# Wider opening buffers, padded halo rows, bias by matmul, 64-row attention and reordered norms in a two-layer fp32 trunk on 8 cores

## The edit

What it does, part by part:

- **Buffers.** Units 4 to 6 go to three additional raw buffers that lie over `HS`; `U_MORE` is one unit earlier. SP waits for the split bias before it issues unit 4.
- **Loads.** Gains, layer-norm rows and spatial weights are laid out in memory as they are stored in SBUF (no broadcast reads, no 256-byte pieces). The spatial weights go to a staging tile, and POOL copies them into place. Only one row of the first gain is loaded, and PE spreads it over 128 rows by a matmul with ones. ACT issues the first bias loads.
- **Bias by matmul.** `add_bias` is now two 512-column matmuls a slab on PE; Gelu reads PSUM directly. DVE and POOL bias adds are gone. Layer norm is wholly on DVE.
- **Padded halo.** `u_halo` gets 64 zero rows, and the halo transposes have the own ones' shape.
- **Norms.** `normed` becomes `gained` (h times gain, no row factor) for own rows at norms 1 to 3, and the halo at norm 1; the factor `h_rstd` is applied at Silu and at the product with `up`, at V and in the rotary table. Residual and gain alternate by halves. The squares of h come after the splits on ACT. At norm 1 halo matmuls are put between the own transposes, and PE's order changes.
- **Attention.** Queries in 2 groups of 8 heads, scores in 64x128 pieces of 64 queries, the mask as a 1-row matmul into PSUM ahead of the scores, exponential straight from PSUM, no halo parts; fewer dummy transposes.

```diff
-        if i < U_MORE: return i % NR, i // NR + 1
+        elif i < NR + NR_FIRST:
+            r = NR + NR_MORE + i - NR
...
+                if i == 4:
+                    sp.wait_ge(b_ready, N_V)
+                    load_bias(sp, 1)
...
-            sp.dma_start(h_halo[:, :], x_halo).then_inc(x_loaded["h"], 16)
+            sp.dma_start(g_pre[0:1, :], gains[0, 0:1]).then_inc(g_row_loaded, 16)
             sp.dma_start(h_own[:, :], x_own).then_inc(x_loaded["o"], 16)
-            gain(g_pre, 0, g_pre_loaded)
+            sp.dma_start(h_halo[:, :], x_halo).then_inc(x_loaded["h"], 16)
...
+            def add_bias(c):
+                pe.wait_ge(b_ones_set, 2)
+                pe.wait_ge(b_ready, c + 1)
+                row = b_sum[:, c % N_V * BANK:(c % N_V + 1) * BANK]
+                nc.tensor.matmul(ps[:, 2 + c % 2, :], b_ones[:, HALO:HALO + P], row, start=False, stop=False)
+                nc.tensor.matmul(ps[:, c % 2, :], b_ones[:, 0:P], row, start=False, stop=False)
...
-                        mm = nc.tensor.transpose(dst[:, P:TOK], u_halo[r][:, i * P:(i + 1) * P], ident[0:HALO, 0:HALO])
+                        mm = nc.tensor.transpose(dst[:, P:2 * P], u_pad[r][:, i * P:(i + 1) * P], ident[:, :])
...
+            def mask_rows(j, g):
+                row = slice(g * HEAD, g * HEAD + 1)
+                nc.tensor.matmul(ps[:, SCORES[j] + g, :], mask_t[row, 0:P], mask_t[row, P:P + BANK], start=True, stop=False)
+            def scores(j):
+                for i in range(4):
+                    for c in range(2):
+                        for g in range(NKV):
+                            mm = nc.tensor.matmul(ps[chunk(c), SCORES[j] + g, i * P:(i + 1) * P], qT[d, 4 * j + i, chunk(c)],
+                                                  kT[d, c, :], start=False, stop=i == 3)
...
+            act.dma_start(sign[B_ROWS, :], b_sign).then_inc(b_loaded, 16)
+            act.wait_ge(b_zeroed, 1)
+            load_bias(act, 0)
+            square_h(0, "o")
             square_h(0, "h")
-            square_h(0, "o")
+            split_bias(0)
...
-                nc.scalar.activation(u_own[c % 2][:, 0:256], ps[:, j % 2, 0:256], ACT.Silu).then_inc(act_own, 1)
+                act.wait_ge(h_root, TILE[2 * layer + 1, "o"] + 1)
+                nc.scalar.activation(u_own[c % 2][:, 0:256], ps[:, j % 2, 0:256], ACT.Silu, scale=h_rstd["o"][:, 0:1]).then_inc(act_own, 1)
...
+            def new_own(n):
+                for o in range(2):
+                    residual(n, "o", [o])
+                    gained(n, "o", half_of(o))
...
-            for s in range(N_U):
-                shift_bias(N_V + s)
-                if s + 1 < N_V:
-                    layer_norm(s + 1)
```

More of the change, by code:

```diff
@@ L100, with raw_plan @@
 XT_HALO_BANK = {0: MIX, 1: MIX, 2: 0}
[L104 to L107, removed]
+WARM_START = 40
+G0_BANKS = (1, 3)
+WARM_NORM = 26
+WARM_KEYS = 8
+WARM_VALUES = 5
+WARM_OUT = 5
 def read_out(j):
     return j + 1 if j <= S_KV else j - S_G1 + S_KV + 2
[L115 to L122, removed]
+def raw_plan():
+    ring, wide = list(range(NR)), [NR + r for r in range(NR_MORE)] + list(range(NR))
+    plan, uses, last = [], {}, {}
+    for i in range(UNITS):
+        if i < NR:
+            r = i
+        elif i < NR + NR_FIRST:
+            r = NR + NR_MORE + i - NR
+        elif i < U_MORE:
+            r = ring[(i - NR - NR_FIRST) % NR]
+        else:
+            r = wide[(i - U_MORE) % (NR + NR_MORE)]
+        uses[r] = uses.get(r, 0) + 1
+        plan.append((r, uses[r], last.get(r)))
+        last[r] = i
+    return plan
+assert (U_MORE - NR - NR_FIRST) % NR == 0
+RAW = raw_plan()
 def down_slots(i):
@@ L330, in gain @@
             def gain(dst, g, signal):
[L331 to L338, removed]
+                sp.dma_start(dst[:, :], gains[g]).then_inc(signal, 16)
             def load_ln(s):
@@ L647, in _ @@
             pe.wait_ge(ident_done, 1)
+            keep_warm(0, WARM_START // 2)
+            pe.wait_ge(ones_set, 1)
+            pe.wait_ge(g_row_loaded, 16)
+            for o, b in enumerate(G0_BANKS):
+                nc.tensor.matmul(ps[:, b, :], ones[:, :], g_pre[0:1, half_of(o)], start=True, stop=True).then_inc(g_spread, 1)
             keep_warm(0, WARM_START)
-            for t in ("h", "o"):
+            for t in ("o", "h"):
                 norm_transposes(0, t)
@@ L852, in square_h @@
                     return
-                for e, o in enumerate(own_halves(n) if n else range(2)):
+                for e in es:
                     if n == 0:
@@ L1353, in _ @@
             gain_own(3, 1)
-            residual(3, "o")
-            normed(3, "o")
+            new_own(3)
             for q in range(2):
                 xt_lo(3, "o", q)
+            dve.wait_ge(h_root, TILE[3, "o"] + 1)
             for i in range(1, NW):
```

663 lines of the change are left out of this document (380 added, 283 removed).

## What the kernel has to compute

```python
def gmlp_mixer(hn, ...):                        # layer 0
    z = gelu(hn @ w_in + b_in); u, v = split(z)
    v = layer_norm(v, ln_g, ln_b)               # over 2048
    # blocks of 128 tokens, 8 groups of 256 columns, masked 128x128 weights
    mixed = einsum('gij,bnjgd->bnigd', ws, v) + b_s
    return (u * mixed) @ w_out
def swa_sink_mixer(...):                        # layer 1
    # 16 query heads of 64, 2 shared K/V heads, rotary positions; a chunk of
    # 64 queries sees its own chunk and the one before it (128 keys)
    # softmax with a learned sink per head, then @ w_o
def swiglu(hn, w_gate_up, w_down):              # after each mixer, d_ff 2816
    gate, up = split(hn @ w_gate_up)
    return (silu(gate) * up) @ w_down
```

## The kernel as it stood

| | us |
|---|---|
| median of 3 runs | 511.51 (510.05 to 538.28) |
| profiled execution, span of its slowest core (core 4) | 524.3 |
| the same execution, slowest core of die 0 (core 2) | 509.0 |
| core 2: PE busy | 471.6 |
| core 2: DVE busy | 344.1 |
| core 2: ACT busy | 273.6 |
| core 2: POOL busy | 66.3 |
| core 2: DMA | 115.07 MB, mean 226 GB/s |

### Profiler output for the unedited kernel

How to read it: one execution, slowest core, us unless ns; L and a number is a source line. 1 busy time by engine, 2 the same in 40 slices (tenths; PEclk the granted TensorE clock), 3 DMA queues, 4 the chain that set the end, 5 groups by cost and what they waited for, 6 DMA issues and landing times.

```text
span 524.3 us, 5376 instructions; the slowest of 8 cores (502.5 to 524.3 us)
## 1 busy us (share of the span) xinstructions
PE 497.1 (95%) x2102; PEld 392.0 (75%) x2102; DVE 343.1 (65%) x349; ACT 273.5 (52%) x306; POOL 69.0 (13%) x67
## 2 busy tenths in 40 slices
PE   5989979999999999999999999969899899999995
PEld 5868766676678777878787788757767788888884
DVE  2665669655244876766665555569975798777762
ACT  4563465534133575644645534565674776666640
POOL 4022238584001400000000000210000100000000
PEclk9888878888688899999999999989889988888887
DMA  8997796876442558956556566317956199999901
GB/s 254 245 298 219 235 274 242 223 209 200 161 160 81 164 202 245 350 207 234 202 201 217 194 231 240 90 71 227 322 173 241 29 350 330 347 342 349 341 34 41
DMA packets 21385, 115.07 MB, mean 219 GB/s; under 512 B 4784, under 2 KB 4912, under 8 KB 8816
## 3 DMA queue, kind: packets, MB, share of 16 engines
q1 hardware_dynamic: 21360, 114.73, 66.4%
HBM read 114.19 MB, written 0.52 MB: 219 GB/s over the span
## 4 chain that ended last, share of the span: by engine, by line
PE 73%; DVE 8%; DMA 6%; ACT 4%; SPq 4%; POOL 2%; issue 2%; DVEq 0%; POOLq 0%; ACTq 0%
PE ps L501 45%; PE ps L508 17%; DMA raw<-weights 5%; DVE WL L1047 2%; PE ps L602 2%; ACT WH L843 2%; PE ps L604 2%; PE ps L587 1%; DMA h_own<-x_own 1%; PE ps L616 1%; SPq L370 1%; PE ps L615 1%; PE ps L617 1%; PE ps L781 1%; ACT xn_own L858 1%
## 5 line engine op out<-in xcount | busy, mean ns | idle before, releaser
L1047 DVE TENSOR_TENSOR WL<-raw,WH 128x2048 fp32r<-128x2048 f32 x98 | 223.3, 2288 | 95.1 <-ACT WH L843 95.1
L843 ACT ACTIVATE WH<-raw 128x2048 fp32r<-128x2048 f32 x98 | 187.3, 1913 | 110.1 <-PE ps L501 77.6
L501 PE MATMUL ps<-WH,XS 128*128 128x512 f32 (+1 forms) x496 | 135.5, 418 | 0.2
L501 PEld LDWEIGHTS ps<-WH,XS 128*128 128x128 f32 x496 | 101.7, 210 | 20.7 <-issue 0.9
L501 PE MATMUL ps<-WL,XS 128*128 128x512 f32 (+1 forms) x248 | 71.3, 413 | 0.0
L501 PE MATMUL ps<-WH,HS 128*128 128x512 f32 x240 | 65.1, 418 | 0.0
L501 PEld LDWEIGHTS ps<-WL,XS 128*128 128x128 f32 x248 | 50.8, 207 | 10.0
L501 PEld LDWEIGHTS ps<-WH,HS 128*128 128x128 f32 x240 | 49.6, 207 | 9.9
L508 PE MATMUL ps<-WH,XS 128*128 128x512 f32 (+1 forms) x160 | 47.0, 419 | 5.7 <-DVE v_halo L1112 5.0
L508 PE MATMUL ps<-WL,XS 128*128 128x512 f32 (+1 forms) x160 | 44.6, 403 | 0.0
L508 PEld LDWEIGHTS ps<-WH,XS 128*128 128x128 f32 x160 | 30.8, 203 | 14.9 <-DVE v_halo L1112 5.9
(11 more groups left out here) (163 smaller groups left out, 466.3 us busy)
## 6 DMA issues: line engine op xcount, KB each, us to landing
raw<-weights SPq DMA_DIRECT2D x98, 1024.0 KB, 7.6
g_pre<-gains SPq DMA_DIRECT2D x4, 512.0 KB, 7.0
bias<-b_in SPq DMA_DIRECT2D x8, 256.0 KB, 14.9
ln<-ln_gb SPq DMA_DIRECT2D x8, 256.0 KB, 10.5
g_post<-gains SPq DMA_DIRECT2D x4, 512.0 KB, 10.2
raw<-weights SPq DMA_DIRECT2D x2, 512.0 KB, 9.0
h_own<-x_own SPq DMA_DIRECT2D x1, 512.0 KB, 6.3
g_q<-gains SPq DMA_DIRECT2D x1, 512.0 KB, 10.3
```

The costliest lines, as they stand in the source:

```text
L501: mm = nc.tensor.matmul(dst, own_part(x, k, part), w[u % NW][:, slot * width:(slot + 1) * width], start=k == first, stop=k == last)
L843: nc.scalar.activation(WH[i % NW][:, :], raw[r][:, :], ACT.Copy).then_inc(w_hi, 1)
L1047: nc.vector.tensor_tensor(WL[i % NW][:, :], raw[raw_use(i)[0]][:, :], f(WH[i % NW][:, :]), ALU.subtract).then_inc(w_lo, 1)
```

## On the chip

New time over old: 0.925, so faster.

The changed kernel takes 472.48 us (median of 4 runs, 471.55 to 472.76) against 510.78 us for the kernel before (4 runs, 509.74 to 538.28). The ratio is 0.925, 95% interval 0.923 to 0.927. That is 38.3 us less by these medians, where 36.6 had been forecast. Comparisons leave disturbed executions out (here the one of 538.28 us, without which the difference is 37.6 us, and two of the seven of experiment 12); where an experiment ran some of its cores at a granted clock of 0.81 from about 370 us on, stages are compared on cores and stretches at 1.00.

What follows compares the result with a forecast made beforehand. PE was taken to bound the first FFN alone, with waits and lower clock before it and DMA close behind in the second. Terms 0 - 21.1 - 2.5 - 4.6 - 2.8 - 4 - 1.6 = -36.6 took 511.5 to 475 us, range 462 to 494.

Steps and rivals of the forecast that it cites:

- Start: From 0 to 14.5 us, up to PE's first real matmul: value 0, from -2 to +6 us.
- I count DVE's first `WL` about where it was: Step for the start: DVE's first `WL` comes no earlier or later despite added clearing and small instructions; value 0.
- rival 2: Start held: ACT's first weight copy waits for late bias rows; +6 to +10 us, 483 us, chance 0.12.
- gMLP: 14.46 to 170.48 us: waits -21.4, bias matmuls +3.7, padded transposes -3.4; sum -21.1, bounds -11 and -23.
- three more buffers and no small pieces: gMLP weight loads: even at the old rate they keep up with PE after seven prefetched units; part of the -21.4.
- Rival 4: Opening finds new waits (SP's `v_normed`, Gelu's `hid_tr`, layer norm on DVE), half of 21.4 stays; 486 us, chance 0.10.
- 22.9 us of waits: gMLP: PE's waits and matmuls at the lower clock behind them; all but 1.5 us to go, -21.4.
- First FFN: Eleven times 0.42 us saved by hidden transposes of one shape: -4.6 us, bounds 0 and -5.
- Norms: Less waiting for squares and root, with reordering: norm 1 -2.5 us, norm 2 -2.8, norm 3 -1.6.
- Attention: To 399.61 us: shorter chain, passed through twice instead of four times in pairs; -4 us, bounds -9 and +4.
- bounds are 0 and 0.1 us more each: Attention: price of the new score instructions, 64 for 32, where old ones take about 0.1 us each.
- Second FFN: PE instructions stay, raw buffers full at the start: 0, up to +3 us if DMA gets less lead.

Runs made afterwards that it cites:

- experiment 12: The kernel of 6 with 20 instead of 40 dummy transposes between the gain row's broadcast and norm 0's transposes: 466.60 us.
- experiment 4: Changed kernel with the bias split moved behind the first weight units on ScalarE and VectorE, SyncE waiting for it at unit 7: 479.36 us, cores at 0.81.
- 6: Changed kernel with the bias split after the second weight unit and slab 0's bias matmuls after unit 1's high pass: 470.19 us.
- experiment 10: Changed kernel with GpSimd back in the gMLP, on the halo's read-out and in layer norm of slabs 1 to 3: 481.88 us.
- 2: Changed kernel with a ring of four raw buffers in the opening again, without the three additional ones: 480.37 us, cores at 0.81.
- 3: Changed kernel with the spatial weights loaded in 256-byte pieces straight into place again, without GpSimd's copies: 480.77 us, cores at 0.81.
- 9: Changed kernel with both the ring of four raw buffers and the spatial weights in small pieces again: 471.21 us.
- experiment 1: Changed kernel with the halo's hidden transposes on 64 rows and columns again: 516.33 us, not used; first FFN slab period 10.08 us against 9.56.
- 11: Changed kernel with the row factor applied to the input again at norm 3, squares and root before the transposes: 483.21 us, cores at 0.81.
- Experiment 7: Changed kernel with the 64 score matmuls reordered so that four neighbours use the same rows and columns of the array: 475.12 us against 471.81.
- experiment 5: The changed kernel again, unchanged: 471.81 us.
- experiment 8: Changed kernel with 40 more dummy transposes ahead of norm 3's transposes, to start the second FFN later: 484.28 us, cores at 0.81.

## Review

### Why the prediction was right, and where it missed

**The sum.** -36.6 forecast, -38.2 measured between the two cores. It came out close partly because misses cancel: +1.6 at the start and +2.5 in the second FFN against -6.7 more in attention. Of its signs, the last gMLP output unit ended at 151.9 us and not near 148, and from the first FFN's last own unit to the second FFN's start it is 59.5 us after 74.0, 14.5 shorter and not 8.

**Start.** Forecast 0, measured +1.6 to the first matmul and +4.2 to unit 1 (19.94 before, 24.18 after). The step that failed is "I count DVE's first `WL` about where it was": that `WL` began at 12.73 us before and at 16.18 us after. ScalarE waited 4.58 us for `b_low`, issued at 3.7 us and there at 12.3. That is rival 2's mechanism, with 3.5 us (experiment 4) instead of 6 to 10. Behind it stood a second cause that the prediction's sum has no term for, the dummy transposes (4, 6, 12): they cost nothing only where they end before the rows arrive.

**gMLP.** Forecast -21.1, measured -20.1. The counted work is now 110.5 + 14.2 + 3.6 + 3.7 = 132.0 us, and most of the 3.9 us over it is in unit 0, which takes 8.1 us for 4.6 of work. Of the causes named, GpSimd on the halo's read-out and in layer norm is shown, with 11.1 us (10); how these two share it isn't separated. Padding is shown with 3.9. The "three more buffers and no small pieces", which the prediction gave as the cure for the weights' arrival, are the step that failed here: they are worth nothing in the changed kernel, singly or together (2, 3, 9). Rival 4 is out, PE being dense from 60 to 125 us. Of the 22.9 us of waits 3.9 stay and 11.1 are shown, so some 8 us are argued only; the spread rows of bias and layer norm and the cut-out source of the spatial weights stay open.

**First FFN.** -4.6 forecast, 5.7 measured by experiment 1. The mechanism held: alternation of 128- and 64-row transposes is what made them cost 0.2 us each and not 0.11. The term was a little small because four transposes with the first matmul close behind take 0.36 us (176.44 to 176.80), not 4 x 0.113. The Trainium skill's page "TensorE: Matmul & The Clock Gate", section "Part 3: Packing small matmuls — row/col tiling", says that weight loads overlap running matmuls only when their row groups differ; the same section also says that a load into the background weight buffer is pulled ahead of running matmuls. Here transposes that share all 128 rows follow each other at 0.11 us, which is less than one of their weight loads takes (0.14 us):

```profile
L652 PEld LDWEIGHTS ps<-ident,u_own 128*128 128x128 f32 x60 | 7.8, 140 | 8.1 <-issue 7.2
```

So loads overlap within the same rows: the measurement decides against the first of the two sentences, as the prediction had expected, and agrees with the second. (The row is of core 3 of the changed kernel: busy us, mean ns, idle us before.)

**Norms.** -2.1, -1.8, -2.0 against -2.5, -2.8, -1.6. What the removal of the root gives, with the halves that it allows, is shown at norm 3 (11). At norm 2 the forecast itself had named why it might be less: the query input's second half is late, and PE waits 0.40 us for it.

**Attention.** The miss in size: -10.7 against -4, outside the bound of -9. The step that failed is the price of the scores, "bounds are 0 and 0.1 us more each": 64 small instructions cost 0.034 us each, 2.2 us in all, where 32 old ones cost 4.2. Experiment 7 gives 2.3 us of the 6.7 to their order alone. Another 2 us may be the discount from the -6 that the chain gave when written out; no run tests it. The rest, some 2.4 us, isn't separated. The mask rows cost about what was forecast (3.4 us busy against 3.7). The values matmuls are where PE's own work shrank most, 5.6 us and 2.3 for the halo's before against 2.2 after, and no experiment took that back (core 2 before, core 3 after):

```profile
L781 PE MATMUL ps<-pT,vz_own 128*128 128x512 f32 x8 | 5.6, 835 | 0.0
```

```profile
L854 PE MATMUL ps<-pT,val 128*64 128x256 f32 x16 | 2.2, 392 | 0.0
```

The Trainium skill, in the same section of the same page, says that matmuls at different tile positions run concurrently. The 1.10 against 2.56 us for the same 32 agree.

**Second FFN.** Forecast 0 with up to +3. Means over cores are 102.9 us after (eight cores) and 101.0 before (cores 0 to 3): +1.9. But the means of the other kernels with all cores at 1.00 there (experiments 5, 6, 7, 9, 10 and 12) lie between 101.9 and 102.7, and single cores of these and of the changed kernel between 100.0 and 104.5, so about 1 to 2 us are the change's. ScalarE waits for `raw` ahead of 22 of the 33 units' copies in both, 24.0 us in all before and 25.1 after, and DMA reaches 1.00 in both. Experiments 8 and 11 have 0.7 and 1.2 us less in this stage than experiment 5, behind a start that is 3.2 and 2.0 us later; a later start far ahead of it (10) and an earlier one (12) go with 0.7 and 0.9 us less as well. So it is not shown that the stage gives back what is won or lost just ahead of it. What its 1 to 2 us more are stays open.

### What to carry to other kernels

Look for small loads that a prologue waits for, and put their consumer behind the second weight unit, not ahead of the first (3.5 us here on the cores that they held). Take GpSimd off a chain on which TensorE depends, and look at the clock behind a wait of PE before pricing it: the 5.26 us of experiment 10 cost 11.1, with the granted clock at 0.50 for the 12 us behind them. Make neighbours on TensorE either alike in shape (9.6 us here) or disjoint in rows and columns (2.3 us), and end a warm-up before the data that TensorE waits for can arrive.

### What the runs showed of the hardware

A GpSimd instruction begun during VectorE's subtraction of a whole weight unit waits for its end. Core 5 of experiment 10:

```profile
76.75 2.27 DVE L1190 TENSOR_TENSOR WL<-raw,WH 128x2048 fp32r<-128x2048 f32 x1
```

```profile
76.90 3.25 POOL L534 TENSOR_TENSOR v_own<-v_own,ln 128x512 f32<-128x512 f32 x1 [8.10 <-DVE v_halo L1305]
80.12 1.30 POOL L534 TENSOR_TENSOR v_halo<-v_halo,ln 64x512 f32<-64x512 f32 x1
```

The instruction that overlaps VectorE's takes 3.25 us and the next one, of the same 512 columns, 1.30. The first ends at 80.15 us, 1.13 us after VectorE (79.02), and the same pair a slab later again ends 1.14 us after it. The 4.18 us of the earlier trace rows fit: VectorE's two subtractions there end at 104.15 us, GpSimd at 105.28, 1.13 us later.

```profile
99.68 4.47 DVE L1047 TENSOR_TENSOR WL<-raw,WH 128x2048 fp32r<-128x2048 f32 x2
```

A granted clock of 0.81 can hold for the whole of the second FFN on single cores. It did so on four or more cores in every execution of experiments 8 and 11, whose edits touch only norm 3, and in none of 5, 6, 7, 9 and 10, on the same two chips. But it isn't tied to such edits: on the chip of experiments 1 to 4, whose edits touch nothing behind the first FFN, at least two cores show a mean clock of 0.96 or less in every execution, and in the profiled ones it is this 0.81; cores 4 to 7 of the kernel before show it too (granted clock 0.81 from 440 to 465 us, second FFN 111.1 to 113.3 us). The stage takes 112.6 us with it (core 3 of experiment 8, from 368.6 us on) instead of 102.7. What sets it off is open; in experiments 8 and 11 it turns 2 to 3 us of a stage into 12 of the kernel.
